# A hybrid decoder layer on eight cores: another order in the mixer's slots, and the softmax's division moved from VectorE to ScalarE

## The chip, the cores and the metric

The kernel runs on all 8 cores of one Trainium2 chip, each with one prompt of 2048 positions and 16 of the 128 sampled sequences. The cores exchange nothing. The metric is the device time in microseconds of the slowest core. TensorE multiplies matrices into PSUM (eight banks of 128 x 512 f32). VectorE and ScalarE read PSUM and SBUF, GpSimd (POOL) reads SBUF only, and SyncE (SP) issues most DMAs. Each engine runs its own program in order and waits on semaphores.

## The reference, cut to what matters

```python
h = LN1(alpha * h + 0.5 * swiglu(h, ffn1))                       # feed-forward 1
qa, ka, va, qr, kr, vr, gr, ga, gb = split(h @ w_in)
# A: window attention, blocks of 128 queries on the block before and their own
s = qa @ ka.T / 8 + bias;  s = where(0 <= dist < 128, s, -inf)
m = max(s.max(-1), sink)
p = exp(s - m);  p = p / (p.sum(-1) + exp(sink - m));  o_attn = p @ va
# R: retention, chunks of 128, per-head decay, rotary q and k
o_ret = (q k^T * decay) v + (q * dec) @ S;  S = g^128 * S + (k * tail)^T v
r = head_group_norm(o_ret) * silu(gr)
h = LN2(alpha * h + (sig(ga) * (o_attn @ w_ao) + sig(gb) * (r @ w_ro)) @ w_o)
h = LN3(alpha * h + 0.5 * swiglu(h, ffn2))                       # feed-forward 2
```

The sampled sequences do the same for one position each, with a cached window and a cached state. The last window's keys and values and the final states are outputs too.

## The kernel before

The 2064 positions of a core (2048 and 16) lie in five groups of 512, 512, 512, 256 and 272 columns. The kernel goes through feed-forward 1 up, feed-forward 1 down with the first layer norm, the mixer, the gates with w_o and the second norm, and feed-forward 2 in the same way. Up-projections are units (j, g): one block of 128 hidden columns for one group, 16 matmuls. Which unit, tile or slot comes when is written out by hand in each engine's program (pe_prog, act_prog, dve_prog, pool_prog, sp_prog).

The mixer works in 16 slots, one for each block of 128 positions. For slot s the steps are these; a step of slot s-1 or s-2 stands between those of slot s.

- ct: one of 25 products that make the transposed q and k of a whole group (the positions' tables of the change's title). CT_SLOT says in which slot each is made; ScalarE copies it out.
- scores: q k^T of the block into banks 0 to 3. ScalarE copies one half to E (act_E), VectorE puts in the other half with copy_predicated (dve_E), and this frees the banks (semaphore d_E). Then VectorE adds the bias Bcomb, takes the maximum and two small steps with the sink (d_max).
- exp: ScalarE, eight heads one by one, with the sums; in the middle of it stand vr, Sb and tg. rec: VectorE makes 1/sum. P: the product of E and 1/sum, on VectorE (dve_P). PT: TensorE transposes it, VectorE masks it into PTm; PV: TensorE multiplies by v in slot s+2; oa: ScalarE copies that out.
- proj_qk, proj_vr, proj_gr, proj_v: the rest of the projections, into banks 0 and 1, 2, 3 and 4. rot: VectorE's two products rA and rB, added by POOL to qk, transposed by a DMA from SP to qkT. vrb: v scaled, ScalarE. tg and sgr: tanh of the gate and the swish, ScalarE and VectorE.
- Retention: rs = k q^T, scm (VectorE), U = k^T v, S (VectorE), Sg = gamma S (POOL), Sb (ScalarE's bf16 copy), ro = scm v + q S. Then head norm: stats, gn (VectorE), a power on POOL (pool_gn), gn2 (VectorE), on (ScalarE), rr = on * sgr (pool_r), and its transpose by DMA.
- state: in slots 8 to 15, two sampled sequences' products with their old state, whose load is issued by SP.

The scores of slot s wait for the last readers of banks 0 to 3 in slot s-1: rot, vr and sgr. POOL also starts two 768 KB loads of gate weights (gw) in slots 2 and 4. The set-up of the bias (two small matmuls, two copies, a store) stands between units 6 and 7 of feed-forward 1. At the very start POOL asks for the weights of unit 0, the transposed x of group 0, three more blocks of weights and the other groups.

## Time and profile before

| | |
|---|---|
| median of 3 runs | 1467.63 us (1461.07 to 1468.4) |
| the profiled execution's own time | 1458.77 us |
| its span, slowest core (7) | 1457.2 us |
| TensorE busy | 1378.1 us, 95% |
| VectorE busy | 682.1 us, 47% |
| ScalarE busy | 349.7 us, 24% |
| GpSimd busy | 285.6 us, 20% |
| first mixer proj_qk to first gate | 505.04 to 742.78 us |

Busy shares are averages over stages with different limits. The span is the time from the first to the last instruction of a core; the execution's own time is a little longer. PE is TensorE, PEld its weight loads, DVE VectorE, ACT ScalarE, POOL GpSimd, SP SyncE; SPq is SP's queue of DMA issues.

### The profile page before, as it was taken

To read this page: it belongs to the slowest core of one execution; us is meant where nothing else is said; L and a number is where in the kernel's file an instruction comes from. 1 tells how busy PE (TensorE), PEld (TensorE's weight loads), DVE (VectorE), ACT (ScalarE), POOL (GpSimd) and SP (SyncE) were. 2 spreads that over 40 slices of the span, in tenths; PEclk is the share of its full clock that TensorE was granted. 3 is DMA by queue.
4 is the path that set the end of the run, shared out by engine and by line. 5 is a ranking of instruction groups with operands and counts; after the bars stand their busy time and mean duration, and the time that the engine had idled before them with its cause. 6 is when DMAs were issued, how large, how long until landed. Compare 5 with 4: busy or idle time off the path is not lost.

```text
span 1457.2 us, 22416 instructions; the slowest of 8 cores (1446.2 to 1457.2 us)
## 1 busy us (share of the span) xinstructions
PE 1378.1 (95%) x7991; PEld 731.3 (50%) x7991; DVE 682.1 (47%) x1161; ACT 349.7 (24%) x859; POOL 285.6 (20%) x312
## 2 busy tenths in 40 slices
PE   5999999999999987899799999989999999999996
PEld 2555555554444443465444445754655555544442
DVE  0222222225555586998853566856222222236554
ACT  1111111111111364666542222221211111100000
POOL 2010001001221133343343222410201112001111
PEclk9999999999999998999999999999999999999998
DMA  9494324403699334232259333562835556133331
GB/s 147 70 148 84 58 52 68 85 17 103 156 191 187 107 57 44 48 71 65 71 85 190 101 90 98 151 146 57 151 73 115 121 109 131 53 123 116 104 116 58
DMA packets 106013, 146.38 MB, mean 100 GB/s; under 512 B 65032, under 2 KB 68880, under 8 KB 105616
## 3 DMA queue, kind: packets, MB, share of 16 engines
q0 software_dynamic: 17024, 54.05, 22.9%
q1 hardware_dynamic: 88880, 90.90, 22.9%
q8 instruction: 66, 1.08, 0.3%
q14 instruction: 43, 0.35, 0.1%
HBM read 154.20 MB, written 32.09 MB: 128 GB/s over the span
## 4 chain that ended last, share of the span: by engine, by line
PE 88%; DVE 5%; DMA 3%; issue 2%; ACT 1%; POOL 0%; DVEq 0%; POOLq 0%; ACTq 0%; SPq 0%
PE ps L806 42%; PE ps L832 21%; PE ps L958 4%; PE ps L1032 3%; PE ps L1075 3%; PE ps L1037 3%; PE ps L1048 2%; PE ps L1053 2%; PE ps L947 1%; PE ps L965 1%; PE ps L866 1%; DMA hT<-hb 1%; DMA qkT<-qk 1%; DVE E L1480 1%; DMA hT<-xT 1%
## 5 line engine op out<-in xcount | busy, mean ns | idle before, releaser
L806 PE MATMUL ps<-hT,wup 128*128 128x512 bf16 (+2 forms) x3520 | 617.6, 338 | 18.9 <-DMA hT<-xT 16.3
L806 PEld LDWEIGHTS ps<-hT,wup 128*128 128x128 bf16 x3520 | 344.5, 98 | 290.9 <-issue 22.7
L1402 DVE TENSOR_TENSOR actT<-sg,ps 128x512 bf16<-128x512 f32 (+2 forms) x220 | 128.5, 584 | 466.5 <-ACT sg L1190 466.0
L832 PE MATMUL ps<-wdn,actT 128*128 128x512 bf16 x1408 | 304.7, 379 | 3.8 <-DVE actT L1402 2.5
L1190 ACT ACTIVATE sg<-ps 128x512 f32<-128x512 f32 (+2 forms) x220 | 113.4, 516 | 497.3 <-PE ps L806 497.3
L832 PEld LDWEIGHTS ps<-wdn,actT 128*128 128x128 bf16 x1408 | 137.4, 98 | 170.6 <-issue 5.6
L604 POOL TENSOR_TENSOR mvt<-mvt,cst 128x1 f32<-128x1 f32 x51 | 58.9, 1155 | 445.4 <-DVE mvt L1426 438.5
L1419 DVE SCALAR_TENSOR_TENSOR xr<-ps,xr 128x1024 f32<-128x1024 f32 x31 | 38.0, 1225 | 110.4 <-PE ps L832 110.4
L958 PE MATMUL ps<-w1b,hT 128*128 128x512 bf16 x256 | 61.2, 395 | 17.4 <-DVE E L1480 17.4
L722 POOL TENSOR_TENSOR mT<-ma,tb 128x512 bf16<-128x512 f32 (+2 forms) x40 | 52.2, 1307 | 110.8 <-DVE tb L1579 96.5
L1032 PE MATMUL ps<-hT,gw 128*128 128x512 bf16 (+2 forms) x320 | 63.3, 341 | 5.1 <-ACT ta L1277 4.6
L1037 PE MATMUL ps<-hT,gw 128*128 128x512 bf16 (+2 forms) x320 | 63.1, 341 | 0.0
L1075 PE MATMUL ps<-wo,mT 128*128 128x512 bf16 x256 | 57.9, 379 | 0.0
L1228 ACT ACTIVATE E<-E,sm 128x128 f32<-128x128 f32 x128 | 49.9, 392 | 29.0 <-DVE sm L1492 29.0
L591 POOL DMA_DIRECT2D wup<-f1u x22 | 12.0, 555 | 221.1 <-PE ps L806 220.3
L649 POOL TENSOR_TENSOR stS<-stS,cst 128x512 f32<-128x512 f32 x16 | 16.6, 1037 | 181.6 <-DMA stS<-st 168.5
L958 PEld LDWEIGHTS ps<-w1b,hT 128*128 128x128 bf16 x256 | 24.8, 101 | 53.1 <-issue 28.3
L1575 DVE SCALAR_TENSOR_TENSOR ma<-ta,ps 128x512 f32<-128x512 f32 (+2 forms) x40 | 23.3, 582 | 58.4 <-PE ps L1048 37.7
L1198 ACT CAST hb<-xr 128x1024 bf16<-128x1024 f32 (+1 forms) x17 | 17.8, 1047 | 136.4 <-DVE xr L1437 73.6
L1437 DVE SCALAR_TENSOR_TENSOR xr<-xr,mvt,lnb 128x1024 f32<-128x1024 f32 (+1 forms) x33 | 42.4, 1284 | 17.1 <-POOL mvt L604 17.1
L1032 PEld LDWEIGHTS ps<-hT,gw 128*128 128x128 bf16 x320 | 31.3, 99 | 30.7 <-issue 6.1
L1037 PEld LDWEIGHTS ps<-hT,gw 128*128 128x128 bf16 x320 | 31.7, 99 | 25.0
(184 smaller groups left out, 1267.8 us busy)
## 6 DMA issues: line engine op xcount, KB each, us to landing
wup<-f1u POOLq DMA_DIRECT2D x22, 512.0 KB, 7.3
wup<-f2u POOLq DMA_DIRECT2D x22, 512.0 KB, 6.0
xr<-xp SPq DMA_DIRECT2D x16, 512.0 KB, 4.9
res<-xr SPq DMA_DIRECT2D x16, 512.0 KB, 7.5
xm<-res SPq DMA_DIRECT2D x16, 512.0 KB, 4.1
res<-xm SPq DMA_DIRECT2D x16, 512.0 KB, 2.7
xr<-res SPq DMA_DIRECT2D x16, 512.0 KB, 3.7
yp<-xr SPq DMA_DIRECT2D x15, 512.0 KB, 2.6
```

The source lines that it names most:

```text
L604: e.tensor_tensor(out=mvt[:, 3:4], in0=mvt[:, 2:3], in1=cst[:, C_MH:C_MH + 1], op=ALU.pow).then_inc(sem("g_rstd"), 1)
L722: e.tensor_tensor(out=mT[g][:, dt, 0:n], in0=ma[v % 2][:, 0:n], in1=tb[v % 2][:, 0:n], op=ALU.add).then_inc(sem("g_m"), 1)
L806: ins = e.matmul(ps[:, b + half, 0:n], lhsT=wup[(j + 2) % 6][:, kc, half, :], rhs=hT[g][:, kc, :], start=(kc == 0), stop=(kc == 7))
L832: ins = e.matmul(ps[0:n, 2 * (i % 3) + dh, :], lhsT=actT[g][:, j, lc:lc + n], rhs=wdn[:, j, dh * 512:(dh + 1) * 512], start=(j == 0), stop ...
L958: ins = e.matmul(ps[:, b, :], lhsT=hT[g][:, kc, lc:lc + 128], rhs=w1b[:, kc, 128 + b * 512:640 + b * 512], start=(kc == 0), stop=(kc == 7))
L1032: ins = e.matmul(ps[:, 0, 0:n], lhsT=gw[dt][:, kc, :], rhs=hT[g][:, kc, :], start=(kc == 0), stop=(kc == 7))
L1037: ins = e.matmul(ps[:, 1, 0:n], lhsT=gw[dt][:, 8 + kc, :], rhs=hT[g][:, kc, :], start=(kc == 0), stop=(kc == 7))
L1075: ins = e.matmul(ps[0:n, 4 + dh, :], lhsT=mT[g][:, kc, lc:lc + n], rhs=wo[:, kc, dh * 512:(dh + 1) * 512], start=(kc == 0), stop=(kc == 7))
L1190: e.activation(out=sg[u % 3][:, 0:n], in_=ps[:, 2 * pair_of(f, u), 0:n], func=AF.Silu).then_inc(sem("a_silu"), 1)
L1228: e.activation(out=E[s % 2][:, h, :], in_=E[s % 2][:, h, :], func=AF.Exp, bias=sm[:, s % 2, 1, h:h + 1], accum_out=sm[:, s % 2, 2, h:h + 1])
L1402: e.tensor_tensor(out=actT[g][:, j, :], in0=sg[u % 3][:, 0:n], in1=ps[:, 2 * pair_of(f, u) + 1, 0:n], op=ALU.mult).then_inc(sem("d_act"), 1)
L1437: e.scalar_tensor_tensor(out=h, in0=h, scalar=mvt[0:n, 3:4], in1=lnw[1][0:n], op0=ALU.mult, op1=ALU.add).then_inc(sem("d_h"), 1)
```

## The change

In each mixer slot the order of the steps is another one on TensorE, ScalarE and VectorE. The division P is now eight ScalarE activations with a per-row scale, in the next slot right behind the copy of E (act_P); VectorE's dve_P is gone. ro of the last block moves into the slot. gn comes behind copy_predicated, rec and PT and stats go to the slot's end. exp's eight heads run without a break. POOL's rr waits for d_max of the slot in place of d_sgr. The odd state product moves behind the next slot's scores. At most two ct products stand in a slot. The bias set-up stands behind 15 units on TensorE and ScalarE and 12 on VectorE. POOL waits for the first weights before it asks for the next three. The last stores count on the semaphores of the others.

```diff
@@ -151,7 +151,7 @@
...
 CT_SLOT = {s: [] for s in range(16)}
-for _g, _slots in ((1, (0, 0, 1, 2, 3)), (2, (4, 4, 5, 6, 7)), (3, (8, 8, 8, 9, 9)), (4, (9, 10, 10, 11, 11))):
+for _g, _slots in ((1, (0, 0, 1, 2, 3)), (2, (4, 4, 5, 5, 6)), (3, (7, 7, 8, 8, 9)), (4, (9, 10, 10, 11, 11))):
     for _c, _s in enumerate(_slots):
@@ -413,8 +413,7 @@
...
             for i in range(4):
-                e.wait_ge(sem("st_h%d" % i), 16 * (x_total(3, i) - (1 if i == (NT - 1) % ring(2) else 0)))
-            e.wait_ge(sem("st_last"), 32)
+                e.wait_ge(sem("st_h%d" % i), 16 * (x_total(3, i) + (1 if i == (NT - 1) % ring(2) else 0)))
             for name in ("st_kws", "st_vws", "st_kn", "st_vn", "st_kwp", "st_vwp", "st_sp"):
@@ -480,9 +479,9 @@
...
                     for dh in range(2):
-                        e.wait_ge(sem("d_last"), dh + 1)
+                        e.wait_ge(sem("d_h"), ln_no(stage, i) + 1 + dh)
                         e.dma_start(out=yp[c0:c0 + n, dh * 512:dh * 512 + 512], in_=xr(stage, i)[:, dh * 512:dh * 512 + 512]
-                                    ).then_inc(sem("st_last"), 16)
+                                    ).then_inc(sem("st_h%d" % (i % ring(stage))), 16)
                     continue
@@ -606,6 +605,8 @@
...
             pool_x(e, 0)
+            e.wait_ge(sem("ld_up0"), 16)
             for j in (1, 2, 3):
@@ -704,7 +705,8 @@
...
             e.wait_ge(sem("a_on"), k + 1)
-            e.wait_ge(sem("d_sgr"), k + 1)
+            e.wait_ge(sem("d_max"), min(k + 3, 16))
             if k >= 2:
@@ -714,7 +716,7 @@
...
-                e.wait_ge(sem("d_P"), 16)
+                e.wait_ge(sem("a_P"), 16)
             if g in (2, 3) and dt == 0:
@@ -919,7 +921,7 @@
...
         def pe_PT(e, k):
-            e.wait_ge(sem("d_P"), k + 1)
+            e.wait_ge(sem("a_P"), k + 1)
             e.wait_ge(sem("a_ct"), ct_until(min(k + 1, 15)))
@@ -1004,13 +1006,16 @@
...
-        def pe_state(e, b):
+        def pe_state(e, b, s):
...
                 e.wait_ge(sem("a_ct"), ct_until(ST_SLOT - 1))
+            e.wait_ge(sem("a_v"), s)
+            e.wait_ge(sem("a_ct"), ct_until(s if b % 2 == 0 else s - 1))
             for h in range(4):
@@ -1106,15 +1111,15 @@
...
         def pe_prog(e):
-            for u in range(7):
+            for u in range(15):
                 pe_unit(e, 0, u)
...
             e.wait_ge(sem("ld_set"), 16 * 7)
-            e.wait_ge(sem("d_act"), 4)
+            e.wait_ge(sem("d_act"), 12)
             e.matmul(ps[0:8, 6, 0:256], lhsT=rb[:], rhs=cset[0:32, S_OH:S_OH + 256], start=True, stop=True).then_inc(sem("set_p"), 1)
...
             e.wait_ge(sem("set_done"), 1)
-            for u in range(7, NU):
+            for u in range(15, NU):
                 pe_unit(e, 0, u)
@@ -1126,37 +1131,36 @@
...
                 pe_scores(e, s)
-                if s >= 2:
-                    pe_ro(e, s - 2)
                 if s == SMP_SLOT + 2:
                     pe_sampled_qkT(e)
+                if s > ST_SLOT:
+                    pe_state(e, 2 * (s - ST_SLOT) - 1, s)
+                if s >= 2:
+                    pe_PV(e, s - 2)
                 for _ in CT_SLOT[s]:
...
                     nct += 1
-                if s >= 2:
-                    pe_PV(e, s - 2)
                 pe_proj_qk(e, s)
+                pe_proj_gr(e, s)
                 if s >= 1:
+                    pe_U(e, s - 1)
                     pe_rs(e, s - 1)
...
                 if s >= ST_SLOT:
-                    pe_state(e, 2 * (s - ST_SLOT))
-                pe_proj_gr(e, s)
+                    pe_state(e, 2 * (s - ST_SLOT), s)
                 if s >= 1:
-                    pe_U(e, s - 1)
+                    pe_ro(e, s - 1)
                     pe_PT(e, s - 1)
-                if s >= ST_SLOT:
-                    pe_state(e, 2 * (s - ST_SLOT) + 1)
                 pe_proj_v(e, s)
-            pe_ro(e, 14)
+            pe_state(e, NS - 1, 16)
             for what, i in order_gates():
...
                     if i == 1:
+                        pe_U(e, 15)
                         pe_rs(e, 15)
-                        pe_U(e, 15)
                         pe_PT(e, 15)
@@ -1211,7 +1215,7 @@
...
             if s >= 2:
-                e.wait_ge(sem("d_P"), s - 1)
+                e.wait_ge(sem("a_P"), s - 1)
             sc = ps[:, 0:4, :].rearrange("p b (h two s) -> p (b h) two s", two=2, s=128)
@@ -1220,11 +1224,6 @@
...
             for h in range(8):
-                if h == 4:
-                    act_vr(e, s)
-                    if s >= 2:
-                        act_Sb(e, s - 1)
-                    act_tg(e, s)
                 e.activation(out=E[s % 2][:, h, :], in_=E[s % 2][:, h, :], func=AF.Exp, bias=sm[:, s % 2, 1, h:h + 1],
@@ -1244,6 +1243,15 @@
...
             ins.then_inc(sem("a_on"), 1)
+        def act_P(e, s):
+            e.wait_ge(sem("d_rec"), s + 1)
+            if s:
+                e.wait_ge(sem("p_PT"), s)
+            for h in range(8):
+                ins = e.activation(out=Pb[:, h, :], in_=E[s % 2][:, h, :], func=AF.Copy, scale=sm[:, s % 2, 0, h:h + 1])
+            ins.then_inc(sem("a_P"), 1)
@@ -1281,14 +1289,14 @@
...
         def act_prog(e):
-            for u in range(7):
+            for u in range(15):
                 act_unit(e, 0, u)
...
             e.copy(out=biasx[:], in_=ps[:, 7, 0:128]).then_inc(sem("set_done"), 1)
-            for u in range(7, NU):
+            for u in range(15, NU):
                 act_unit(e, 0, u)
@@ -1310,22 +1318,27 @@
...
                     e.copy(out=qkT32[:].rearrange("p a b -> p (a b)"), in_=ps[:, 5, 0:256]).then_inc(sem("a_sqT"), 1)
+                if s >= 1:
+                    act_P(e, s - 1)
                 for _ in CT_SLOT[s]:
...
                     act_oa(e, s - 2)
+                    act_Sb(e, s - 1)
                     act_on(e, s - 2)
                 act_exp(e, s)
+                act_tg(e, s)
+                act_vr(e, s)
                 act_v(e, s)
...
                     e.copy(out=ksb[:], in_=kaT[:, SEQ:SEQ + NS]).then_inc(sem("a_qs"), 1)
-                if s == 15:
-                    e.wait_ge(sem("p_so"), NS)
-                    e.copy(out=oTs[:], in_=ps[:, 4, 384:512]).then_inc(sem("a_oTs"), 1)
+            act_P(e, 15)
+            e.wait_ge(sem("p_so"), NS)
+            e.copy(out=oTs[:], in_=ps[:, 4, 384:512]).then_inc(sem("a_oTs"), 1)
             late = None
@@ -1336,9 +1349,9 @@
...
                     if i == 0:
+                        act_oa(e, 14)
                         act_Sb(e, 15)
                         act_on(e, 14)
-                        act_oa(e, 14)
                     if i == 4:
@@ -1461,7 +1474,7 @@
...
                 e.scalar_tensor_tensor(out=h[:, c], in0=h[:, c], scalar=mvt[:, 3:4], in1=lnw[1][:, c], op0=ALU.mult, op1=ALU.add
-                                       ).then_inc(sem("d_last"), 1)
+                                       ).then_inc(sem("d_h"), 1)
@@ -1479,9 +1492,11 @@
...
             if s >= 2:
-                dve_gn2(e, s - 2)
+                dve_gn(e, s - 2, own)
             e.wait_ge(sem("d_E"), s + 1)
             own.done(e.tensor_tensor(out=x[:], in0=x[:], in1=Bcomb[:], op=ALU.add))
+            if s >= 2:
+                dve_gn2(e, s - 2)
             own.wait()
@@ -1554,13 +1569,6 @@
...
             e.reciprocal(out=q[:, 0, :], in_=q[:, 0, :]).then_inc(sem("d_rec"), 1)
-        def dve_P(e, s):
-            e.wait_ge(sem("d_rec"), s + 1)
-            if s:
-                e.wait_ge(sem("p_PT"), s)
-            e.tensor_tensor(out=Pb[:], in0=E[s % 2][:], in1=sm[:, s % 2, 0, :].unsqueeze(2).to_broadcast([128, 8, 128]), op=ALU.mult
-                            ).then_inc(sem("d_P"), 1)
@@ -1657,7 +1665,7 @@
...
             own = Own(e)
-            for u in range(4):
+            for u in range(12):
                 dve_unit(e, 0, u)
@@ -1666,34 +1674,25 @@
...
             e.tensor_tensor(out=pmask[:], in0=cset[:, S_TRI:S_TRI + 128], in1=ident, op=ALU.subtract).then_inc(sem("d_set"), 1)
-            for u in range(4, NU):
+            for u in range(12, NU):
                 dve_unit(e, 0, u)
...
             for s in range(16):
-                if s >= 2:
-                    dve_stats(e, s - 2, own)
-                if s >= 1:
-                    dve_rec(e, s - 1, own)
-                if s >= 2:
-                    dve_gn(e, s - 2, own)
                 dve_E(e, s, own)
-                if s >= 1:
-                    dve_P(e, s - 1)
                 dve_rot(e, s)
...
                 dve_sgr(e, s)
+                dve_rec(e, s, own)
                 if s >= 1:
                     dve_PT(e, s - 1)
+                    dve_stats(e, s - 1, own)
                 if s == SMP_SLOT:
...
                     dve_sampled_dot(e, own)
-            dve_stats(e, 14, own)
-            dve_rec(e, 15, own)
             dve_gn(e, 14, own)
-            dve_P(e, 15)
             dve_gn2(e, 14)
```

## Rows read from the trace of the kernel before

**Rows 1.** Cores view: span and mean granted clock of two cores.
```profile
core 3: 1456.5 us, clock 0.990
...
core 7: 1457.2 us, clock 0.990
```

The columns are the stretch in us from the span's start, its length, then busy us (and count) of PE, PEld, DVE, ACT and POOL, the granted clock, the DMA engines' busy share and GB/s.

**Rows 2.** Windows view, core 7, mixer: slots 0 to 3, 4, 5 to 15.
```profile
505.04:559.86 54.82, 47.51 (x314) 23.66 (x312) 46.94 (x91) 34.75 (x116) 20.58 (x20) 1.00 0.25 45
559.86:584.26 24.40, 14.91 (x87) 6.87 (x86) 12.74 (x24) 10.03 (x33) 5.81 (x5) 0.79 0.59 58
584.26:742.78 158.52, 140.39 (x1056) 83.20 (x1057) 138.76 (x264) 100.79 (x344) 62.69 (x54) 0.98 0.25 59
```

The columns of a timeline are start and duration in us, the engine, the line, the operation, output and inputs, the shape, the count, and in brackets the engine's idle time before it and what ended that.

**Rows 3.** Timeline of TensorE, one slot.
```profile
669.35 3.61 PE L958 MATMUL ps<-w1b,hT 128*128 128x512 bf16 x16 [0.81 <-DVE E L1480]
...
677.95 1.00 PE L1016 MATMUL ps<-qkT,stR 128*128 128x1 f32 x8
...
678.82 0.61 PE L974 MATMUL ps<-w1b,hT 128*128 128x128 bf16 x8
...
679.36 0.61 PE L888 MATMUL ps<-kaT,qaT 64*128 64x256 bf16 x8
...
683.91 3.61 PE L958 MATMUL ps<-w1b,hT 128*128 128x512 bf16 x16 [2.49 <-DVE E L1480]
```

**Rows 4.** Timeline of ScalarE in the same slot.
```profile
675.01 1.15 ACT L1257 ACTIVATE vrb<-ps,cst 128x128 bf16<-128x128 f32 x4 [0.42 <-PE ps L947]
...
677.60 0.60 ACT L1252 ACTIVATE sgr<-ps 128x512 f32<-128x512 f32 x1 [0.93 <-PE ps L965]
...
678.09 0.40 ACT L1228 ACTIVATE E<-E,sm 128x128 f32<-128x128 f32 x1
...
680.12 1.01 ACT L1216 COPY E<-ps 128x1024 f32<-128x1024 f32 x1
```

**Rows 5.** Timeline of VectorE in the same slot.
```profile
673.93 1.22 DVE L1520 TENSOR_TENSOR rA<-ps,rot 128x1024 f32<-128x1024 f32 x1
...
678.52 0.68 DVE L1567 SCALAR_TENSOR_TENSOR sgr<-sgr,ps 128x512 f32<-128x512 f32 x1
...
680.63 0.89 DVE L1534 BATCH_NORM_STATS2 gst<-ps 128x6 f32<-128x128 f32 x4 [0.23 <-PE ps L918]
...
681.44 0.15 DVE L1554 TENSOR_TENSOR sm<-sm 128x8 f32<-128x8 f32 x1
...
682.38 1.29 DVE L1480 COPY_PREDICATED E<-pmask,ps 128x1024 f32<-128x1024 int32 x1
...
683.81 1.22 DVE L1484 TENSOR_TENSOR E<-E,Bcomb 128x1024 f32<-128x1024 f32 x1
```

**Rows 6.** Timelines of POOL and VectorE: Sg in a slot, and the mixer's end.
```profile
679.01 1.04 POOL L697 TENSOR_TENSOR Sg<-Sst,cst 128x512 f32<-128x512 f32 x1
...
744.45 1.23 DVE L1562 TENSOR_TENSOR Pb<-E,sm 128x1024 bf16<-128x1024 f32 x1
...
744.59 1.97 POOL L702 TENSOR_TENSOR gmv<-gmv,cst 128x4 f32<-128x4 f32 x1 [2.48 <-DVE gmv L1543]
```

**Rows 7.** Timelines around the two gate-weight loads.
```profile
527.22 1.23 SPq L521 DMA_TRANSPOSE qkT<-qk  x1
...
527.93 0.62 POOL L664 DMA_DIRECT2D gw<-wg  x1
...
556.00 1.22 SPq L521 DMA_TRANSPOSE qkT<-qk  x1
...
556.15 0.64 POOL L664 DMA_DIRECT2D gw<-wg  x1
...
571.07 0.58 PE L908 MATMUL ps<-qkT 128*128 128x128 bf16 x4 [7.59 <-DMA qkT<-qk]
```

**Rows 8.** Windows view, core 3, its slot 4.
```profile
560.61:581.86 21.25, 14.15 (x87) 6.78 (x86) 12.73 (x24) 9.99 (x33) 5.81 (x5) 0.84 0.52 65
```

**Rows 9.** Timeline of TensorE near the start.
```profile
34.23 10.52 PE L806 MATMUL ps<-hT,wup 128*128 128x512 bf16 x48 [1.86 <-DVE actT L1402]
```

## The prediction

> **What bounds the kernel now.** I read the cores first: all eight end within 11 us, and core 3 is only 0.7 us behind the slowest, core 7 [rows 1]. So a gain counts only as far as core 3 has it too. Then the windows. The mixer's 16 slots and nothing else are reordered, and they take 237.74 us of core 7's 1457.2: four slots in 54.82, the slot of the fifth query block in 24.40, the last eleven in 158.52, or 14.4 each [rows 2]. In the last eleven TensorE is busy 140.39 us, VectorE 138.76: neither is full, both are close, so the order decides. (The page has 95% of TensorE busy over the span; in the feed-forward stages the change touches next to nothing.)
>
> The timeline of one slot shows which wait ends last. From proj_qk to the next proj_qk it is 14.56 us [rows 3]. TensorE has done scores, ro and PV and then sits 2.49 us until VectorE's copy_predicated has freed the score banks. That copy starts at 682.38 though ScalarE's copy of E was done at 681.13 [rows 3, 4]: VectorE was still in stats, rec and gn [rows 5]. VectorE bounds a slot, with its 12.6 busy us (138.76 / 11) in one row.
>
> **The change part by part.** I count one slot from the end of copy_predicated (0), with pitches from these rows.
>
> *The division.* VectorE loses one operation of 1.23 us [rows 6]. ScalarE gains eight of 128x128. The nearest rows: vr, four in 1.15 from PSUM, so eight in 2.2; exp, 0.39 each, so 3.1 [rows 4]. I take 2.3. It starts right behind the E copy, at -1.4, and ends at 0.9 (bound 1.7). The oa and Sb casts, some 0.6 each, fit in before "on", which waits for VectorE until 3.1. Cost nothing at either bound; without that cover 0.2 to 1 us a slot.
>
> *The new order, ScalarE's chain.* gn now stands between copy_predicated and the Bcomb add. rec and gn together are 0.94 [rows 5], of which gn (five instructions) some 0.57. The add runs from 0.6 to 1.85. POOL's power for gn becomes ready during it. When this happened at the mixer's end, beside a VectorE operation with two SBUF inputs (1.23 from 744.45, so to 745.68), the power lasted 1.97, to 746.56: 0.88 beyond it [rows 6]. So it ends at 2.73, gn2 follows, and the reduction starts at 2.93. Reduction 1.33 (as the add's 1.23 and a gap) and two small ones (the 0.15 of rec's row and a gap, 0.25 each) put d_max at 4.7. Then exp undivided, 8 x 0.39 = 3.1 from 4.85, its sink 0.1, tg 0.49, vr 1.15: vrb is ready at 9.7, and the next scores, which wait for it, can start at 9.8.
>
> *TensorE's chain.* The same instructions in another order. From proj_qk's start to the next scores it is 10.01 now [rows 3]. The odd state product (0.87) leaves the stretch; ro comes in, priced at most as v, eight 128-column products in 0.54. With the 0.24 from copy_predicated to proj_qk the next scores start at 0.24 + 10.01 - 0.87 + 0.54 = 9.92. From scores' start to ScalarE's E copy is 0.76, that takes 1.01 and a 0.1 gap, copy_predicated 1.29 [rows 3, 4, 5]: 3.16. Both chains give a slot of about 13.1.
>
> *VectorE's tail.* sgr can start at 8.75 (behind tg). Behind it stand rec 0.37, PT and stats; sgr and PT are 1.8 (2.11 between the rows, less 0.31 waiting), stats 0.81. The tail ends at 11.73, just as the E copy does (11.77). But rec's first addition has two SBUF inputs, and POOL's rotation and Sg now run beside it: from the start of rA (4.7 here) to that of Sg is 5.08 (673.93 to 679.01), so the rotation ends at 9.82 and Sg at 10.82, while rec wants to start at 9.35 [rows 5, 6]. No row has an addition waiting where another POOL instruction follows. The bounds: no wait, slot 13.1; wait for the running one, +0.45, slot 13.5; wait for Sg too, the tail ends at 13.1, slot 14.4. I take the middle one: in rows 6 the waiting power got its turn when the holder ended.
>
> The Trainium skill's rule here (SBUF — State Buffer, "Who interferes with whom") is that a VectorE instruction with two SBUF inputs and a GpSimd instruction that reads SBUF exclude each other, the first one running to its end. The stretched power agrees, and by that rule rec waits at least to 9.82. A sum without it has slots of 13.1, about 5 us less in all.
>
> *Special slots.* Slots 0 and 1 lack gn, but have exp's table load and the sampled sequences' rotation and transposes on the way; I take 26.7 for the two, a little under the 27.4 that the first window gives for two (54.82 / 2) [rows 2]. Two 512-wide ct products stand in slots 4 and 5: 3.46 us in a gap that hides some 1.7; the vr chain hides part of the rest, +1.1 each, 14.6. In 9 to 11 two narrow ones and the state product overfill the gap by 0.2: 13.7. The new table order (three per slot down to two) is worth only that evenness. Slot 15 ends at the first gate, 11.0 after its proj_qk (ro(14) and one state product changed sides); behind it come division and oTs copy, ready long before gate 1 needs ta, so nothing is added. Sum: 26.7 + 8 x 13.5 + 2 x 14.6 + 3 x 13.7 + 11.0 = 216.0, against 237.74: -21.7.
>
> *The stall in it.* Of the 24.40 us some 10 are a wait and the half clock behind it (granted 0.79): qkT's transpose was issued at 556.00, POOL's gw load at 556.15, and TensorE got qkT at 571.07. The earlier pair, transpose 527.22 and gw 527.93, stalled nobody [rows 2, 7]. Now the transpose no longer waits for the next slot's ro. It goes out at about 10.0, gw behind Sg at 10.8. The 0.8 us is like the pair that went well, and 9 us of slack stand before its reader. I count the stall gone. It is in the 21.7, but core 3's is smaller, 21.25 for that slot [rows 8], so core 3 gains only 21.7 - 3.15 = 18.5. It becomes the slowest core, at 1456.5 - 18.5 = 1438.0.
>
> *SP's queue.* The odd state product now comes after the next scores. The load of the following odd state waits for it, and the next qkT transpose stands behind that load in SP's queue. So in slots 8 to 14 it leaves at 11.5 and not 10.0, 7.6 us before rs(s) needs it. Free if it lands inside that.
>
> *Start, set-up, end.* POOL waits for the first weights before it asks for the next. The transposed x of group 1 is late by 1.86 already (the row names VectorE's actT, which had long been done, so it was this DMA) [rows 9]. The same bytes go before it, so an earlier first product is given back there; bounds -1.9 and, if POOL's wait empties the queue, +2. I take 0. The two set-up products and their stop move from unit 7 to 15 with the same copies behind: 0. The counters of the last stores: 0. The pool_r wait keeps rr off VectorE's small additions and has slack: 0.
>
> **Numbers.** The profiled execution took 1458.77, span 1457.2 and 1.6 around it. After: 1438.0 + 1.6 = 1439.6, -19.2. The median of the runs is 1467.63, 8.9 above that execution; I carry the difference over: 1448.4, say 1448.
>
> **The rivals.**
> - *No lock on rec*: 10 slots 0.45 shorter, -4.5: 1444. For it: an addition as short may slip in between two instructions of POOL. 0.12.
> - *rec waits for Sg too*: 0.9 more in eight plain slots, about 0.7 in three, 0.9 in two: +11, 1459. POOL's instructions follow each other at once, which speaks for it. 0.20.
> - *The stall stays*, or comes at another transpose: core 7 loses 10 of its 21.7 again, core 3 some 7: 1455. Against it the 0.8 us. 0.10.
> - *Slower: qkT behind the state load.* Landing L after issue costs (L - 7.6) in seven slots. It turns the whole into a loss from 7 x (L - 7.6) = 19.2 + 7.3 (the margin), L = 11.4. At the 15.07 of rows 7 it would be +52: 1500. For it: the load leaves right ahead of the transpose. Against: it is a third of gw, and the transposes behind it now stall nobody. 0.06.
> - *The change does nothing*, another chain holding the slot at 14.4 as now: 1460 to 1468. 0.05.
> - The forecast: 0.47.
>
> Under 0.5% (7.3 us, about what a measurement of this kernel can tell from no change) is above 1460.3. Half the Sg case's spread crosses it. Faster 0.80, same 0.12, slower 0.08. The range, 1438 to 1463, goes from the unlocked case with nothing lost at the start and the runs' own 7 us spread, to the Sg case with a few us more. The forecast's own range is 1441 to 1454.
>
> **What would show it.** From proj_qk to proj_qk 13.5 in slots 12 to 14, with scores released by vrb; VectorE's wait before copy_predicated near nothing; the gn power 1.9 to 2.0 us long; rec's addition 0.6 rather than 0.15 (1.5 if it waits for Sg); the eight divisions in 2.1 to 3.1 and never waited for; no long wait for qkT; start unchanged. Wrong it would be if rec shows 1.5, if a DMA wait stands ahead of rs, or if "on" releases later than d_max.

## The result and the profile after

| | before | after |
|---|---|---|
| median of 4 runs | 1465.81 us (1461.07 to 1468.4) | 1440.82 us (1436.19 to 1449.1) |
| the profiled execution's own time | 1458.77 | 1443.58 |
| its span, slowest core (7) | 1457.2 | 1442.0 |
| first mixer proj_qk to first gate, core 7 | 237.74 | 221.22 |

The ratio is 0.9852, with an interval of 0.9825 to 0.9879: faster by 1.5%, about 22 us. The unaltered kernel, run again beside the experiments, gave 0.9844 [0.9825, 0.9863]. Some executions of these kernels had some of their cores at a lower granted clock and took 1.5% to 19% longer; ratios and medians leave them out, and the profile of experiment 1 is of such a one, where two cores are slower behind the mixer but not in it.

The cores view of after, the rows that answer to [rows 1]:

```profile
core 3: 1439.9 us, clock 0.992
...
core 7: 1442.0 us, clock 0.990
```

The windows view of after, core 7, the same three stretches and columns as in [rows 2]:

```profile
504.48:560.65 56.17, 48.84 (x314) 24.29 (x313) 44.52 (x87) 43.01 (x147) 23.11 (x20) 0.97 0.30 50
560.65:575.52 14.87, 13.48 (x93) 7.02 (x92) 11.85 (x24) 12.01 (x40) 6.59 (x6) 1.00 0.37 76
575.52:725.70 150.18, 139.24 (x1049) 84.05 (x1048) 124.85 (x257) 122.97 (x429) 71.70 (x55) 0.97 0.28 63
```

The slot of the fifth block fell from 24.40 to 14.87 us, the last eleven from 158.52 to 150.18, and the first four rose by 1.35. VectorE lost 13.9 busy us in the last eleven, ScalarE gained 22, and TensorE's work is the same. The slots did not get shorter by what either of the two engines gained or lost.

A plain slot of after. The timeline of core 7, TensorE's rows of it:

```profile
685.63 3.61 PE L960 MATMUL ps<-w1b,hT 128*128 128x512 bf16 x16 [1.11 <-DVE E L1493]
...
695.23 0.61 PE L890 MATMUL ps<-kaT,qaT 64*128 64x256 bf16 x8
695.96 1.02 PE L1021 MATMUL ps<-qkT,stR 128*128 128x1 f32 x8
697.42 0.41 PE L940 MATMUL ps<-PTm,vtok 128*64 128x512 bf16 x2 [0.44 <-DVE PTm L1544]
...
699.31 1.01 PE L960 MATMUL ps<-w1b,hT 128*128 128x512 bf16 x2 [1.26 <-DVE E L1493]
```

VectorE in the same slot:

```profile
684.09 1.29 DVE L1493 COPY_PREDICATED E<-pmask,ps 128x1024 f32<-128x1024 int32 x1
...
688.06 0.17 DVE L1564 SCALAR_TENSOR_TENSOR gmv<-gmv 128x4 f32<-128x4 f32 x1 [0.98 <-POOL gmv L703]
...
689.75 0.17 DVE L1507 TENSOR_TENSOR sm<-sinkb,sm 128x8 f32<-128x8 f32 x1
...
694.55 0.61 DVE L1569 TENSOR_TENSOR sm<-sm 128x8 f32<-128x8 f32 x1
...
696.98 0.88 DVE L1549 BATCH_NORM_STATS2 gst<-ps 128x6 f32<-128x128 f32 x4
697.78 1.28 DVE L1493 COPY_PREDICATED E<-pmask,ps 128x1024 f32<-128x1024 int32 x1
```

ScalarE and POOL in the same slot, two timelines:

```profile
683.88 2.44 ACT L1253 ACTIVATE Pb<-E,sm 128x128 bf16<-128x128 f32 x8
...
693.74 1.11 ACT L1265 ACTIVATE vrb<-ps,cst 128x128 bf16<-128x128 f32 x4
...
695.99 1.01 ACT L1220 COPY E<-ps 128x1024 f32<-128x1024 f32 x1 [0.28 <-PE ps L890]
```

```profile
686.05 1.90 POOL L703 TENSOR_TENSOR gmv<-gmv,cst 128x4 f32<-128x4 f32 x1 [3.53 <-DVE gmv L1558]
...
693.85 1.28 POOL L686 TENSOR_TENSOR qk<-rA,rB 128x512 bf16<-128x512 f32 x1
695.08 1.05 POOL L698 TENSOR_TENSOR Sg<-Sst,cst 128x512 f32<-128x512 f32 x1
```

The slot is 699.31 - 685.63 = 13.68 us, against 14.56 in [rows 3]. (It runs from the proj_qk of slot 13 to that of slot 14. The one ahead of it and the one behind it, on core 6, where TensorE's clock stayed up, are 13.33: from ScalarE's copy to copy_predicated they have 0.43, not 0.78.) Both fall into the same six pieces: proj_qk to scores 10.01 before and 9.60 now; scores to ScalarE's copy of E 0.76 and 0.76; that copy 1.01 and 1.01; from its end to copy_predicated 1.25 and 0.78; that 1.29 and 1.28; and to proj_qk 0.24 and 0.25. So 0.41 came from TensorE's order and 0.47 from VectorE's: of the work that stood between the copy of E and copy_predicated, less is left over. No piece is the division.

One thing outside the mixer was longer on the two slowest cores. The timeline of core 3 of after, at the gates:

```profile
919.75 1.87 SPq L496 DMA_TRANSPOSE hT<-hb  x1
920.03 2.19 POOL L590 DMA_DIRECT2D wup<-f2u  x4
...
939.32 1.05 ACT L1202 CAST hb<-xm 128x1024 bf16<-128x1024 f32 x1 [13.77 <-DMA hT<-hb]
940.27 0.39 ACT L1285 ACTIVATE ta<-ps 128x272 f32<-128x272 f32 x1
```

The transpose of the hidden state goes out 0.28 us ahead of four weight loads, lands 19.5 us behind its issue, and ScalarE's cast of the next tile waits 13.77 us for it. Behind that cast stands ta, which TensorE's gates wait for: 8.3 us on core 3 (5.3 before), 6.1 on core 7 (4.6 before). The wait moves between cores: before, four cores had it (2.4 to 5.3 us); after, only these two; in the profile of experiment 6, the same kernel again, cores 0 and 1 (1.9 and 5.4).

### The profile page after: what moved, and what is told of

Read it like the earlier page. It is cut to its first block, busy times and chain, and to the rows that moved or that the text cites. A ratio compares the mean times of both kernels' runs of the same rounds, so it can differ in the third digit from the quotient of the medians.

```text
span 1442.0 us, 22560 instructions; the slowest of 8 cores (1428.0 to 1442.0 us)
## 1 busy us (share of the span) xinstructions
PE 1376.8 (95%) x7991; PEld 733.1 (51%) x7991; DVE 662.9 (46%) x1145; ACT 383.2 (27%) x987; POOL 296.0 (21%) x312
## 3 DMA queue, kind: packets, MB, share of 16 engines
q8 instruction: 66, 1.08, 0.3%
## 4 chain that ended last, share of the span: by engine, by line
PE 83%; DVE 6%; issue 3%; ACT 3%; DMA 2%; POOL 2%; DVEq 0%; POOLq 0%; ACTq 0%; SPq 0%
PE ps L808 43%; PE ps L834 21%; PE ps L1037 3%; PE ps L1042 3%; PE ps L1080 3%; PE ps L960 2%; PE ps L1053 2%; PE ps L1058 2%; PE ps L868 2%; ACT E L1227 2%; DMA hT<-hb 1%; POOL gmv L703 1%; DMA hT<-xT 1%; DVE sm L1503 1%; DVE sm L1569 1%
## 5 line engine op out<-in xcount | busy, mean ns | idle before, releaser
L808 PE MATMUL ps<-hT,wup 128*128 128x512 bf16 (+2 forms) x3520 | 617.1, 338 | 18.9 <-DMA hT<-xT 16.3
L1450 DVE SCALAR_TENSOR_TENSOR xr<-xr,mvt,lnb 128x1024 f32<-128x1024 f32 (+1 forms) x33 | 42.4, 1284 | 16.7 <-POOL mvt L603 16.5
```

Source lines behind the costliest of these rows:

```text
L808: ins = e.matmul(ps[:, b + half, 0:n], lhsT=wup[(j + 2) % 6][:, kc, half, :], rhs=hT[g][:, kc, :], start=(kc == 0), stop=(kc == 7))
L1450: e.scalar_tensor_tensor(out=h, in0=h, scalar=mvt[0:n, 3:4], in1=lnw[1][0:n], op0=ALU.mult, op1=ALU.add).then_inc(sem("d_h"), 1)
```

## The experiments

A stretch k below goes from the proj_qk of slot k to the next. Mixer sums are from the first proj_qk to the first gate: before 233.0 to 237.7 over the eight cores (mean 235.4), after 215.4 to 221.2 (mean 217.9). A dip is a short time in which TensorE's granted clock was at its lower level (1.2 GHz, not 2.4).

**1. The stall alone.** The kernel before, with POOL's second load of gate weights moved behind rr.

```diff
-                if s in (2, 4):
-                    pool_gw(e, s // 2 - 1)
+                if s == 2:
+                    pool_gw(e, 0)
...
                     pool_r(e, s - 2)
+                if s == 4:
+                    pool_gw(e, 1)
```

> The kernel before, with POOL's second gate-weight load issued behind rr of that slot (some 7 us later) and nothing else changed. Theory (a transpose issued at the same moment as a POOL load waits for that load to end): the stall of slot 4 is gone, that slot takes 14.3 to 15 us on every core where it took 24.4 on core 7 and 21.3 on core 3, and the time falls by 7 to 10 us, to about 1457. Rival (a transpose suffers whenever gate weights are in flight): the stall comes back at a neighbouring transpose, the mixer stays within 2 us and the time too.

Measured: 0.9925 [0.99, 0.9951]. The view of the tile qkT gives the time from a transpose's issue to its landing. On core 7, around slot 4, it has for the kernel before and for this one:

```profile
DMA to landing us min/median/max: 14.8/14.8/14.8
```

```profile
DMA to landing us min/median/max: 3.1/3.1/3.1
```

The load now leaves 7.5 us behind the transpose (563.02 and 555.52), and the transpose takes 3.1 us and not 14.8. Stretch 4 is 13.8 to 14.0 us on all eight cores, where it was 19.6 to 24.4. The other stretches stay (14.6 in 8 to 11), and the mixer sums are 228.4 to 230.6. So the stall came from the two DMAs leaving within 0.15 us: it is 0.75% of the kernel, about 11 us, and half of what the change brought. The expectation had 7 to 10, and 14.3 to 15 for the slot.

**2. Nearer than the change has it.** The kernel after, with that load right behind the rotation, so that transpose and load leave at nearly one time.

```diff
                 e.tensor_tensor(out=qk[s % 2][:, :, 64:128], in0=rA[:, :, 1, :], in1=rB[:, :, 0, :], op=ALU.add).then_inc(sem("g_rot"), 1)
+                if s == 3:
+                    pool_gw(e, 1)
```

> The changed kernel, with the second gate-weight load issued right behind the rotation of slot 3, at the moment when SP issues the transpose of the same block, in place of 0.8 us later. Theory: the stall is back, 5 to 10 us of waiting for qkT in slot 4 on most cores, the time 1446 to 1451. Rival (the stall depended on something else of the old order): no wait for qkT over 1 us and the time within 2 us of the changed kernel's 1441.

Measured: 0.9807 [0.9788, 0.9826], no stall. Timelines of core 7:

```profile
553.32 0.64 POOL L665 DMA_DIRECT2D gw<-wg  x1
...
553.52 1.22 SPq L520 DMA_TRANSPOSE qkT<-qk  x1
```

The load went 0.20 us ahead of the transpose, nothing waited, and stretch 4 stayed at 14.9. My theory missed here. The transpose was held up, though: the tile's view has 7.8 us to landing on core 7 and 9.4 on core 3 (7.8 to 9.8 over the eight), against 3.1 in the kernel after. But rs reads it at 564.75, 11.2 us behind its issue, so the new order hides that. A load just behind the transpose, and not ahead of it, was still untried. The ratio is 0.4% below that of the kernel after, with intervals that just touch. The mixer is not shorter (216.8 to 221.3, mean 218.6). What the profile has less of is the wait for ta: no core has it. Whether moving the load did that, no run here shows.

**3. Just behind.** As 2, with one short addition on POOL ahead of the load.

```diff
+                if s == 3:
+                    e.tensor_tensor(out=es_t[:], in0=cst[:, 0:128], in1=cst[:, 0:128], op=ALU.add)
+                    pool_gw(e, 1)
```

> The changed kernel with POOL's second gate-weight load issued about 0.2 us behind SP's transpose of slot 3: behind the rotation stands a small addition of 0.45 us, and then the load, which without that addition had gone out 0.19 us ahead of the transpose and stalled nobody. Theory (a transpose is held up when POOL's load starts within some tenths of a us behind it, as at 0.15 in the kernel before): 4 to 8 us of waiting for qkT in slot 4 on most cores. Rival (the stall of the kernel before had another cause): no such wait, slot 4 at 14.9 as in the changed kernel.

Measured: 0.99 [0.9872, 0.9927]. Timelines of core 5:

```profile
553.23 1.22 SPq L520 DMA_TRANSPOSE qkT<-qk  x1
...
553.40 0.64 POOL L665 DMA_DIRECT2D gw<-wg  x1
...
569.51 0.59 PE L913 MATMUL ps<-qkT 128*128 128x128 bf16 x4 [4.89 <-DMA qkT<-qk]
```

The tile's view of the same core:

```profile
DMA to landing us min/median/max: 16.0/16.0/16.0
```

Now all eight cores wait for qkT, 1.7 to 5.1 us each (4 to 8 were expected), and stretch 4 is 16.3 to 21.9. Some 0.4 us in the load's issue turned 7.8 to 9.8 us into 12.9 to 16.3. The theory holds with a second number beside the gap: what the reader can spare, 11.2 us here.

**4. The order alone.** The kernel after with the division back on VectorE, ahead of the rotation's products, as dve_P did it.

```diff
-                if s >= 1:
-                    act_P(e, s - 1)
...
+                if s >= 1:
+                    dve_P(e, s - 1)
```

> The changed kernel with the division back on VectorE, one operation between the bias and maximum steps and the rotation. Theory (VectorE's tail ends last): rA starts 1.14 us later, sgr no longer waits for tg, rec still waits for POOL's rotation, and the tail ends 1.0 us later: slots of 14.4 to 14.6 in place of 13.3 to 13.7, time about 1455. Rival (ScalarE's chain and TensorE's order set the slot, the tail has room): slots of 13.5 and a time within 3 us of 1441.

Measured: 0.9949 [0.9928, 0.997]. VectorE's timeline, core 6, a stretch of 14.38 us without a dip:

```profile
704.72 1.30 DVE L1490 COPY_PREDICATED E<-pmask,ps 128x1024 f32<-128x1024 int32 x1
...
708.69 0.17 DVE L1561 SCALAR_TENSOR_TENSOR gmv<-gmv 128x4 f32<-128x4 f32 x1 [0.98 <-POOL gmv L703]
...
710.57 1.23 DVE L1574 TENSOR_TENSOR Pb<-E,sm 128x1024 bf16<-128x1024 f32 x1
...
715.76 1.08 DVE L1566 TENSOR_TENSOR sm<-sm 128x8 f32<-128x8 f32 x1
...
719.12 1.27 DVE L1490 COPY_PREDICATED E<-pmask,ps 128x1024 f32<-128x1024 int32 x1
```

From one copy_predicated to the next (14.40 us) VectorE has one named wait, 0.98 for the power. Here VectorE does bound the slot; the stretch ahead of it, in which proj_qk took 4.7 us by a dip, is just as long (14.35). The new order with the division left in it is worth nothing beyond the stall: 0.9949 beside experiment 1's 0.9925, mixer sums 228.7 to 233.9.

**5. The division alone.** The kernel before with the division on ScalarE, behind the copy of E, all else in the old order.

```diff
+                if s >= 1:
+                    act_P(e, s - 1)
...
-                if s >= 1:
-                    dve_P(e, s - 1)
```

> The kernel before with only the division moved: eight ScalarE activations behind the copy of E, in the old order. Theory (VectorE bounds the old slot): slots fall by about 1.1 us to 13.4 to 13.5, the stall in slot 4 stays, the time is about 1450. Rival (the order is what matters; ScalarE, whose exp and casts now come later, takes over): slots stay over 14.2 and the time over 1460.

Measured: 0.9993 [0.998, 1.0007]. Timelines of core 3, VectorE in a plain slot and TensorE's product of the positions' tables in stretch 7:

```profile
671.99 1.23 DVE L1532 TENSOR_TENSOR rA<-ps,rot 128x1024 f32<-128x1024 f32 x1 [0.81 <-PE ps L958]
...
676.76 0.69 DVE L1522 TENSOR_TENSOR Sst<-Sg,ps 128x512 f32<-128x512 f32 x1 [1.82 <-PE ps L898]
```

```profile
618.15 1.67 PE L866 MATMUL ps<-hT,w1a 128*128 128x256 bf16 x8 [2.66 <-ACT qaT L1207]
```

My theory, that VectorE's busy time sets the old slot, fell here. The stretches of 14.6 us stay at 14.6. VectorE has 1.2 us less to do and waits for proj_qk (0.81) and for U (1.82) instead. Two more things cancel. The stall shrank (stretch 4: 14.3 to 17.9): the load now left 0.59 us ahead of the transpose, which took 7.6 to 9.3 us and was waited for by 0.3 to 2.1. And stretches 7 and 8 grew from 13.8 and 14.6 to 16.5 to 18.3: three tables stand ahead of the end of each, their banks are freed by ScalarE's copies, and those now stand behind 2.4 us of division.

**6. The kernel after, unaltered.**

> The changed kernel once more, unaltered, as the yardstick for the kernels run beside it. Every theory expects the ratio to the kernel before inside 0.9825 to 0.9879, slots of 13.3 to 13.7 from slot 8 on and 1.9 us for the power of gn.

Measured: 0.9844 [0.9825, 0.9863], median 1439.75, mixer sums 215.4 to 221.1.

**7. rec behind PT and stats.** The kernel after with VectorE's 1/sum taken out of the way of POOL's rotation.

```diff
                 dve_sgr(e, s)
-                dve_rec(e, s, own)
                 if s >= 1:
                     dve_PT(e, s - 1)
                     dve_stats(e, s - 1, own)
+                dve_rec(e, s, own)
```

> The changed kernel with rec moved from ahead of PT to behind stats, when POOL's rotation and Sg are over. Theory (rec's addition, held up by the rotation, stands in VectorE's tail, and the tail ends last): the addition takes 0.15 in place of 0.64 us, copy_predicated starts 0.4 earlier, slots 8 to 14 take 13.0 to 13.4, the time falls by 3 to 5 us against the changed kernel. Rival (TensorE's order and ScalarE's chain end as late as the tail): the addition is short, but slots change by under 0.15 and the time by under 1.5 us.

Measured: 0.9831 [0.981, 0.9852]. The intervals overlap with the unaltered kernel's; the slots tell them apart. VectorE and TensorE of core 3, in stretch 3:

```profile
555.30 0.15 DVE L1569 TENSOR_TENSOR sm<-sm 128x8 f32<-128x8 f32 x1
...
554.94 0.41 PE L940 MATMUL ps<-PTm,vtok 128*64 128x512 bf16 x2 [0.47 <-DVE PTm L1544]
```

The addition is 0.15 us again. Stretches without a dip: 3 from 15.5 to 14.7, 4 from 14.9 to 14.2, 6 from 13.8 to 12.9, 7 from 13.3 to 12.9, 13 from 13.7 to 13.3, 11 from 13.0 to 13.3. The least mixer sum falls from 215.4 to 212.7. So the expectation held in part. The median came 2.6 to 3.7 us lower, at the edge of the 3 to 5. But of slots 8 to 14 only stretch 13 lost 0.4; 8 to 10 stayed at 13.6 to 13.7, where TensorE still makes tables when copy_predicated is over, and 12 and 14 at 13.3.

**8. The weights of the second feed-forward wait.** The kernel after, with POOL's four loads held until the transpose that they crossed has landed.

```diff
                     if i == GEND[3] + 2:
+                        e.wait_ge(sem("t_hT"), 16 * (NT + 11))
                         for j in range(4):
```

> The changed kernel, in which POOL asks for the first four weight blocks of feed-forward 2 only when the transpose of the tile issued just ahead has landed. Theory (a transpose issued just ahead of a POOL load waits for the load; behind the mixer that stops ScalarE and then TensorE for 6 to 8 us on some cores): the wait of a gate for ta goes from 6 to 8 us to nothing on cores 3 and 7, from first gate to end the cores take 715 to 716 us or less in place of 716 to 719, the time falls by 2 to 5 us. Rival (the next transpose, issued while the load runs, is held up as long): the wait moves one tile on, the time is the same.

Measured: 0.9834 [0.9817, 0.9852], five runs within 1.1 us (1437.18 to 1438.28). No core waits for ta any more; in the unaltered kernel beside it core 0 waited 1.9 and core 1 5.4. The mixer is unmoved. Holding the loads has a price: from the first gate to the end the cores take 708.8 to 711.4 us, where those of the kernel after that do not wait for ta take 708.1 to 708.6. The interval overlaps with the unaltered kernel's.

**9. The small parts undone.** POOL's wait at the start, the bias set-up's place, and what rr waits for.

```diff
-            e.wait_ge(sem("ld_up0"), 16)
...
-            e.wait_ge(sem("d_max"), min(k + 3, 16))
+            e.wait_ge(sem("d_sgr"), k + 1)
...
-            for u in range(15):
+            for u in range(7):
```

> The changed kernel with three small parts undone: POOL does not wait for the first weights before it asks for the next, the bias set-up stands behind 7 units (4 on VectorE) as before, and rr waits for d_sgr instead of d_max. My theory has all three at nothing: the first product again at 16.3 us and the one of group 1 again 1.8 to 1.9 late, the mixer's slots (sum 215 to 221 in the changed kernel) unmoved within 1 us, and the ratio to the kernel before within 0.002 of the changed kernel's 0.984 to 0.985. The rival: the wait of rr is needed, since rr would start while VectorE's addition of Bcomb or the small steps run and would lock them; then the slots are 0.3 to 0.7 longer, the mixer 5 to 10 us, and the ratio 0.988 to 0.991.

Measured: 0.9851 [0.9823, 0.9878], mixer sums 215.4 to 221.5: nothing. On core 7 the first product came at 15.46 and the one of group 1 was 2.78 late, where after has 16.31 and 1.81. What the wait costs at the start comes back at the next group: that product starts at 34.12 without the wait and at 33.67 with it.

**10. The old order of the tables.**

```diff
-for _g, _slots in ((1, (0, 0, 1, 2, 3)), (2, (4, 4, 5, 5, 6)), (3, (7, 7, 8, 8, 9)), (4, (9, 10, 10, 11, 11))):
+for _g, _slots in ((1, (0, 0, 1, 2, 3)), (2, (4, 4, 5, 6, 7)), (3, (8, 8, 8, 9, 9)), (4, (9, 10, 10, 11, 11))):
```

> The changed kernel with the old order of the positions' tables: one 512-wide product each in slots 4, 4, 5, 6, 7 and three 256-wide in slot 8. The prediction called the new order worth only evenness. The two products of slot 5 become one (12.8 there in the changed kernel, where it was no dearer), slot 7 loses its two small ones for a wide one, and slot 8 has three. So I expect slots 4 to 9 to sum to the same within 1.5 us (the changed kernel's slower cores have 82 to 84 for the six), and the ratio within 0.002 of 0.984 to 0.985. The rival: three products in one slot overfill the gap of TensorE that hides them, slot 8 is longer by 1 to 1.5 us and no other slot is shorter: +1 us in all, which only the slots can show. A loss of over 3 us would speak against both.

Measured: 0.9873 [0.984, 0.9906]. The intervals overlap; in the slots the two least mixer sums, both of core 6, are 217.5 and 215.4. Stretches 7 and 8, with three tables ahead of their end, are 14.7 and 15.3 against 13.3 and 13.7 (+3.0); stretch 4 is 13.2 against 14.9, 5 is 14.1 against 12.7, 6 is 13.2 against 13.8, and they give back 0.9. So it is 2 us, a little more than either side expected, and it is a price of this order: in experiment 5, with the division on ScalarE in the old order, the same tables cost 3 to 4 us in each of stretches 7 and 8.

**11. Both repairs**, 7 and 8 together.

> The changed kernel with two repairs: rec stands behind PT and stats in VectorE's order, so that its additions do not wait for POOL's rotation; and POOL's loads of the second feed-forward's up weights wait until the transpose of the hidden state that they crossed has landed. Alone they gave 0.9831 and 0.9834 of the kernel before, the unaltered one beside them 0.9844. If the two are independent, as I think (one shortens slots 3, 4 and 7 by 0.3 to 0.9, 2.3 to 3.7 us a core, the other takes a wait of 1.5 to 5 us out of the gates on two cores), they add up: 1433 to 1436 us, 0.980 to 0.983, faster than both kernels. The rival: TensorE's clock takes back what the slots give, since fewer pauses mean more throttled stretches; then 0.983 to 0.985.

Measured: 0.9795 [0.9773, 0.9817], 1433.38 us (1433.09 to 1433.96): faster than both kernels, by 30 us than the one before and some 7 than the one changed. That is more than the two alone add up to (0.0013 and 0.0010 of 0.0049), within the width of the intervals. The rival on the clock is not borne out: the eight cores have 12 dips in the mixer, the kernel after had 14. Timelines of core 3, the end of a stretch of 13.29 us, TensorE, ScalarE and VectorE:

```profile
664.77 3.40 PE L961 MATMUL ps<-w1b,hT 128*128 128x512 bf16 x15 [1.38 <-DVE E L1494]
...
661.84 1.01 ACT L1221 COPY E<-ps 128x1024 f32<-128x1024 f32 x1 [0.28 <-PE ps L891]
...
663.25 1.27 DVE L1494 COPY_PREDICATED E<-pmask,ps 128x1024 f32<-128x1024 int32 x1
```

From the copy of E to copy_predicated there are 0.40 us left, of 0.78 in the changed kernel. No core waits for ta.

**12. The power out of the addition's way.** As 8, with gn, then rec, at the slot's end, copy_predicated behind them, and gn2 between that and the addition of Bcomb.

```diff
             if s >= 2:
-                dve_gn(e, s - 2, own)
+                dve_gn2(e, s - 2)
...
-            if s >= 2:
-                dve_gn2(e, s - 2)
...
                 dve_sgr(e, s)
-                dve_rec(e, s, own)
                 if s >= 1:
                     dve_PT(e, s - 1)
                     dve_stats(e, s - 1, own)
+                    dve_gn(e, s - 1, own)
+                dve_rec(e, s, own)
```

> As the kernel with the late weights alone (0.9834), but gn goes out at the slot's end, ahead of rec and of copy_predicated, and gn2 stands between copy_predicated and the addition of Bcomb. So POOL's power runs beside copy_predicated and not beside the addition. This asks what the stretched power of 1.9 us costs. If it is the delay of ScalarE's chain that sets the slot, as the prediction had it, the power is back at 1.0 us, the maximum is ready 0.9 to 1.2 us earlier and so is vrb, and the slots of 13.3 to 13.7 fall to 12.7 to 13.0: 0.978 to 0.980. If VectorE's loop (copy_predicated, addition, rA and rB, sgr, PTm, stats, rec) sets it, the 0.57 us of gn that now stand ahead of copy_predicated are lost there, the slots are 13.7 to 14.2, and the ratio is 0.984 to 0.988. I hold the second for a little likelier, since the division alone has shown that this loop and not the sum of VectorE's work sets the slot.

Measured: 0.9889 [0.9868, 0.991], slower than 8. Timelines of core 6, POOL, TensorE, ScalarE and VectorE:

```profile
696.06 1.02 POOL L703 TENSOR_TENSOR gmv<-gmv,cst 128x4 f32<-128x4 f32 x1 [2.47 <-DVE gmv L1557]
```

```profile
683.68 3.61 PE L961 MATMUL ps<-w1b,hT 128*128 128x512 bf16 x16 [2.18 <-DVE E L1494]
...
693.28 0.61 PE L891 MATMUL ps<-kaT,qaT 64*128 64x256 bf16 x8
```

```profile
694.04 1.01 ACT L1221 COPY E<-ps 128x1024 f32<-128x1024 f32 x1 [0.28 <-PE ps L891]
```

```profile
682.16 1.27 DVE L1494 COPY_PREDICATED E<-pmask,ps 128x1024 f32<-128x1024 int32 x1
...
686.46 0.17 DVE L1506 TENSOR_TENSOR sm<-sinkb,sm 128x8 f32<-128x8 f32 x1
...
693.07 0.69 DVE L1542 TENSOR_TENSOR PTm<-ps,trib 128x1024 bf16<-128x1024 bf16 x1 [1.41 <-PE ps L932]
...
695.26 0.38 DVE L1554 BATCH_NORM_AGGREGATE gmv<-gst 128x2 f32<-128x6 f32 x4
...
696.24 1.27 DVE L1494 COPY_PREDICATED E<-pmask,ps 128x1024 f32<-128x1024 int32 x1
```

The power is 1.02 us again, and the maximum is ready 3.2 us behind copy_predicated, not 4.5. Yet scores still start 9.60 us behind proj_qk, as in the kernel after, and the plain slots are 14.1: gn now delays copy_predicated to 1.19 us behind the copy of E (ended 695.05). Set beside experiment 11, from which this kernel differs in gn and gn2 alone, the plain slot grew from 13.29 to 14.09 and that delay from 0.40 to 1.19: the same 0.8. So the stretched power costs the slot nothing, and what stands ahead of copy_predicated costs it in full. The second reading of the expectation was nearer, though VectorE is not busy all of its loop (it waits 1.41 us for the transposed P), and the time is above its range. Part of that can be the clock: the eight cores have 31 dips in the mixer, against 18 in experiment 8.

## Why the prediction came out as it did

1448 was forecast, 1438 to 1463 the range; 1440.82 was measured. Faster, as forecast, and some 7 us more than it. Step by step:

- **The carried difference, not the sum, holds the miss.** I took the median to lie 8.9 above the profiled execution, as before. The profiled execution of before took 1458.77, below every run in the first table; that of after took 1443.58, 2.8 above its median. Against that execution the sum itself was 4.0 us too low (1439.6), by the clock and the wait for ta below. The two errors have opposite signs, so the nearness of 1448 is partly luck. The profiled executions differ by 15.2, the ratio says 21.7 (17.7 to 25.7 by its interval); the 19.2 lies between.
- **"VectorE bounds a slot"** failed. Its busy time and the wait for copy_predicated in [rows 3] looked alike, but experiment 5 took 1.2 us from VectorE and no plain slot moved. By the rows, what sets the old slot is a loop through two engines. From proj_qk TensorE works without idle time to scores, 10.01 us later [rows 3], and on to ro, which ends at 680.52. Only then can VectorE do stats (it waits 0.23 us for ro in [rows 5]), rec and gn, and behind them copy_predicated. ScalarE's copy of E, over at 681.13, comes in time. The division lies outside the loop. The last row of ro:

```profile
680.30 0.22 PE L918 MATMUL ps<-Sb,qkT 128*128 128x128 bf16 x1
```

  A dip shows that TensorE's part counts. The windows view of before, core 7, stretches 13 and 14, columns as in [rows 2]:

```profile
698.49:714.75 16.26, 13.48 (x92) 7.60 (x92) 12.84 (x26) 8.82 (x30) 5.81 (x5) 0.90 0.22 58
714.75:729.32 14.57, 11.80 (x92) 7.18 (x92) 12.75 (x26) 8.81 (x30) 5.79 (x5) 1.00 0.25 64
```

  TensorE took 1.68 us more and the slot grew by 1.69. The sentence becomes true once the order is changed: in experiment 4 VectorE runs without a named gap but 0.98. So neither half alone takes more than 0.2 us off a plain slot, and together, in the time, they give some 11 us. The diagnosis was wrong for before, and the sum came out because I costed the new slot from its own chains and not from VectorE's busy time.
- **The dips were overlooked, and help explain the gain.** I took the old slots as they stood, dips included (on core 7, outside the stall, in stretches 13 and 15, 1.6 to 1.7 us each), and costed the new ones without any. So 3.3 of the 21.7 rested on dips that nothing in my text took away. In the traces they did get fewer. By the records of the granted clock, the mixer has, over eight cores, 26 in experiment 1 (no stall, old order), 29 in experiment 5, 32 in experiment 4 and 31 in experiment 12, but 14 in after and 10 to 18 in experiments 2, 3 and 6 to 11. Twelve fewer, at 1.1 to 2.5 us, are some 2 to 4 us of the 11.6 by which the mean mixer sum fell from experiment 1 to after (229.5 to 217.9). Why the two groups differ, no run here isolates.
- **The new plain slot, 13.5**, held: 13.3, 13.7 and 13.3 in stretches 12 to 14 where TensorE's clock did not dip. The steps of the one shown above (13.7), counted from the end of copy_predicated (685.38): power 1.90 long (1.97 forecast); maximum ready at 4.54 (4.7); exp from 4.69 (4.85); vrb at 9.47 (9.7); scores at 9.85 (9.92); copy of E done at 11.62 (11.77); next copy_predicated at 12.40 (12.18).
- **The two chains** were called equal, at 9.8 and 9.92. TensorE's is the one that counts; in experiment 12 exp starts 3.7 us behind copy_predicated and not 4.7, and scores did not come earlier.
- **rec waits for the rotation and not for Sg**: held. Its addition started at 694.55 and lasted 0.61; the rotation ended at 695.13. In experiment 4 it was 1.08, also to the rotation's end (716.82). It got its turn between two instructions of POOL that follow each other at once. The Trainium skill (SBUF — State Buffer, "Who interferes with whom") says that a VectorE instruction with two SBUF inputs and a GpSimd instruction that reads SBUF exclude each other for a whole instruction; the 1.90 of the power and the 0.61 and 1.08 of rec agree with that. Its price, 0.45 in each of ten slots, was mis-sized: experiment 7 took 0.4 to 0.9 off stretches 3, 4, 6, 7 and 13 alone, 2.7 us of the mixer and not 4.5.
- **P on ScalarE, 2.3 and free**: 2.44, between the bounds, and nothing waited for it. It is free only with at most two tables in a slot: with three it stands ahead of the copies that free TensorE's bank (experiments 5 and 10). "The new table order is worth only that evenness" was mis-sized: it is worth 2 us.
- **Stretches 3 and 4 at 14.6 each**: mis-sized. 15.5 and 14.9. PV stands ahead of the two 512-wide products and waits 1.35 us for PTm (core 6; 1.44 on core 3), which rec's locked addition has delayed; with rec behind, they are 14.7 and 14.2. It is made up elsewhere, as a core without dips shows (core 6, sum 215.43, forecast 216.0): the first two 25.6 (26.7), stretches 3 and 4 30.3 (29.2), the eight plain ones 106.5 (108), 8 to 10 41.1 (41.1), the last 11.9 (11.0).
- **The stall goes**: held, and by the step given. The load left 0.79 us behind the transpose (555.52, 554.73 on core 7), which landed in 3.1 us. Experiments 2 and 3 add that the new order would have hidden up to 11.2 us, and that at 0.16 us it would not have been enough. The price was right too: 9.5 us on core 7. On the time of the slowest core it is half of the gain.
- **Core 3 gains 18.5 in the mixer**: 18.55, in part by luck: it has two dips before (3.5 us) and one after (1.5). On core 7 it was 16.5, not 21.7, since after four stretches have a dip, where before it had two outside the stall: the 16 matmuls of proj_qk, 3.61 us elsewhere, took 5.30 in such a one. So core 7 stayed the slowest, and core 3, which was to end at 1438.0, ended at 1439.9.
- **Nothing added behind the mixer**: not so on the two slowest cores. From the first gate to the end core 7 went from 714.4 to 716.3, and core 3 from 715.8 to 719.3, by the wait for ta that the crossing of a transpose and four loads makes. The crossing was there before (core 3: 10.75 us on the cast, 5.3 on TensorE), on four cores then and on two after, so that the change lengthened it is not shown. I had looked at the one wait for qkT and not for others of the same make. Experiment 8 takes it away.
- **qkT behind the state load**: 684.04 the load, 684.53 the transpose, and no wait for it in any slot. **Start, set-up, end and rr at nothing**: held (experiment 9).

## What to carry to other kernels

An engine that is busy nearly all of a stage, with a wait for it in the profile, is not yet its bound: write down the pieces of one period from the timelines of all engines, and ask whether the operation you take away is one of them. Where two parts of a change each look like a gain, price each in the order that the other makes, for here each alone took at most 0.2 us off a plain slot, and together they took 0.9 to 1.3. When a DMA wait is found, look for other pairs of the same kind in the whole trace; here one was left in, and taking it out brought about as much as repairing the slots.

## What the hardware showed that I had not expected

- What a DMA transpose from SP takes beside a 768 KB load of POOL depends on tenths of a microsecond, by issue to landing over the eight cores: 3.0 to 3.7 us with the load 0.79 or more behind it; 6.5 to 8.0 with it 0.70 to 0.71 behind (the kernel before, slot 2); 11.1 to 16.3 with it 0.14 to 0.17 behind; 7.8 to 9.8 with it 0.20 ahead; 7.6 to 9.3 with it 0.59 ahead. So 0.71 was not harmless, as the prediction took it to be: [rows 7] are of core 7, where nothing waited, but cores 0, 3 and 4 waited 0.7 to 1.0 us. Why, no run here shows.
- The dips move between cores from run to run, at 1.1 to 2.5 us each. The slots with less idle time on TensorE had no more of them: 26 to 32 on the eight cores with plain slots of 14.1 to 14.6 us, 10 to 18 with slots of 13.3 to 13.7.
- With both repairs the times are not only shorter but even: 0.9 us between four runs, where the changed kernel had 12.9 in its first four and 3.4 in the four of experiment 6.
